# Hybrid pooling and latent-attention layer on 8 cores: loads, product order and engine shares ahead of the attention loop

### Which function is being tuned?

```python
shift, scale, gate = ada_params(c, ada_w, ada_b)          # silu(c) @ ada_w + ada_b, also for the context's c_ctx
hx = rms_norm(x, norm_g) * (1 + scale) + shift            # hc alike from ctx
ux, gpx, qax, kvax, gmx, mpx, mmx = split_in(hx @ w_in)
# queries and keys through low ranks (256 and 128), rotary part of 64; softmax over 1024 + 256 keys, 16 heads
attn = block_attention(q_nope, q_rope, [kn_x, kn_c], [kr_x, kr_c], [v_x, v_c])
# pooling mixer: 4 groups of 256 features, mean over windows of 2, 4, 8, 16 tokens, minus the token itself
pool = einsum(pooled(ux) - ux, w_pool) * pool_scale
y = (sigmoid(mp) * ((pool * silu(gp)) @ w_proj_pool) + sigmoid(mm) * ((attn * silu(gm)) @ w_proj_mla)) @ w_out
out = rms_norm(x + gate * y, final_g)
```

### Which lines change?

Token pieces get buffers of their own (`xa`, `xs`, laid over the later `qnope` and `whi`), and the first is loaded in two halves with a semaphore each. The window matrix is sent as int8 on the hardware queue and widened by GpSimd; the halo rows are sent as 16 rows, twice, into a zeroed buffer. Fewer warm-up matmuls run. The scale products follow the pooling sums pair by pair, token tile 1 is turned behind them, and the core's own tokens are turned later, into banks of `psS`. GpSimd forms the gained sums of the first two groups (`gtH0`), ScalarE those of the other two in new places. At the end of the front the last key tile comes ahead of the query product, the first branch is split around the turning of `qn`, its low half is shared by GpSimd and VectorE, and the latents are turned ahead of the rotary query product.

```diff
-WARM_UP = 30
-WARM_TOKENS = 18
-WARM_SCALE = 3
+WARM_UP = 28
+WARM_TOKENS = 11
-FIRST_PIECES = [("x", 0), ("scale", 0), ("scale", 1), ("scale", 2), ("scale", 3), ("x", 1), ("shift", 0), ("x", 2),
-                ("shift", 1), ("x", 3), ("shift", 2), ("x", 4), ("shift", 3), ("qa", 0), ("u", 0), ("qn", 0),
-                ("qn", 1), ("qr", 0), ("u", 1), ("kb", 0), ("u", 2), ("u", 3)]
+FIRST_PIECES = [("scale", 0), ("scale", 1), ("scale", 2), ("scale", 3), ("shift", 0), ("shift", 1), ("shift", 2),
+                ("shift", 3), ("qa", 0), ("u", 0), ("qn", 0), ("qn", 1), ("qr", 0), ("u", 1), ("kb", 0), ("u", 2),
+                ("u", 3)]
...
-    uses = [("kv", t) for t in range(NKT - 1)] + [("qa", 0), ("kv", NKT - 1)]
+    uses = [("kv", t) for t in range(NKT)] + [("qa", 0)]
...
         def x_tile(t):
-            return raw(("x", t // 2))[:, (t % 2) * D:(t % 2 + 1) * D]
+            home = xa if t < 2 else xs[:, t // 2 - 1, :]
+            return home[:, (t % 2) * D:(t % 2 + 1) * D]
...
+            def tokens(j):
+                sp.dma_start(xs[:, j - 1, :], k.xk[j]).then_inc(x_in[j + 1], 16)
...
                 if p == ("scale", 0):
-                    sp.dma_start(xh[0:HALO_ROWS, :], k.xh).then_inc(halo_in, 16)
+                    sp.dma_start(xa[:, 0:D], k.xk[0][:, 0:D]).then_inc(x_in[0], 16)
+                    sp.wait_ge(xh_zero, 1)
+                    for r in (0, LO_ROWS):
+                        sp.dma_start(xh[r:r + 2 * HALO, :], k.xh).then_inc(halo_in, 16)
+                    sp.dma_start(win8[:], k.win).then_inc(win_in, 16)
                 if p == ("scale", 2):
                     sp.dma_start(wkv[:], k.wkv).then_inc(kv_in, 16)
+                if p == ("scale", 3):
+                    sp.dma_start(xa[:, D:2 * D], k.xk[0][:, D:2 * D]).then_inc(x_in[1], 16)
+                if p[0] == "shift":
+                    tokens(p[1] + 1)
...
-            pool.dma_start(win[:], k.win).then_inc(win_in, 16)
+            pool.wait_ge(win_in, 16)
+            nc.gpsimd.tensor_copy(win[:], win8[:]).then_inc(win_rdy, 1)
             pool.wait_ge(wgL_rdy, 4)
+            for kt in range(KT):
+                nc.gpsimd.tensor_scalar(gtH0[:, :, kt, :], ws[:, 0:2, kt, :], gain[:, kt, 0:1], None, ALU.mult
+                                        ).then_inc(gtH_rdy, 1)
...
-            low(("u", 0))
-            low(("u", 1))
+            low_part(nc.gpsimd, ("u", 0), 2, 0, PW // 2).then_inc(lo_pool, 1)
...
+            low(("u", 1))
...
@@ TensorE
             ada(0)
             window(0)
             window(1)
-            turn_tokens(1, range(0, 1))
+            turn_rows(0)
             window(2)
             window(3)
-            turn_tokens(1, range(1, 2))
             ada(1)
-            turn_rows(0)
-            for kt in range(4, KT):
-                window(kt)
+            window(4)
+            window(5)
             turn_rows(1)
+            window(6)
+            window(7)
+            ada(2)
+            turn_tokens(1)
+            turn_rows(2)
+            pe.wait_ge(win_act, KT // 2)
+            pe.wait_ge(win_dve, KT // 2)
+            latents_of(0, range(0, 4))
+            ada(3)
+            latents_of(0, range(4, 6))
+            turn_rows(3)
+            latents_of(1, range(0, 6))
+            turn_tokens(2)
+            latents_of(0, range(6, KT))
+            latents_of(1, range(6, KT))
             turn_own(0)
             turn_own(1)
-            ada(2)
-            warm(WARM_SCALE)
-            turn_rows(2)
-            ada(3)
...
-            latents_of(0, range(0, 2))
-            turn_rows(3)
-            latents_of(0, range(2, 6))
-            latents_of(1, range(0, 6))
-            latents_of(0, range(6, KT))
-            latents_of(1, range(6, KT))
-            for t in range(2, NKT):
+            for t in range(3, NKT):
...
+            latents_of(NKT - 1)
+            pe.wait_ge(kvrow_rdy, 1)
...
             p = ("qa", 0)
...
-            latents_of(NKT - 1)
-
+            branch_in(0, range(0, 6))
             ps = w_bank(("qnT", 0))
...
+            branch_in(0, range(6, KT))
...
-            branch_in(0)
...
+            turn_latents()
             p = ("qr", 0)
...
-            turn_latents()
             branch_in(1)
```

More of the change, by code:

```diff
@@ L23 @@
 BF16 = mybir.dt.bfloat16
+I8 = mybir.dt.int8
 ACT = mybir.ActivationFunctionType
@@ L91 @@
 UNIT_PIECES = {"gm": 2, "gp": 2, "mp": 2, "mm": 2, "pp": 2, "pm": 1, "mix": 1, "wo": 4}
-RAW_KINDS = ("scale", "shift", "x", "qn", "qr", "kb", "mix", "gate")
+RAW_KINDS = ("scale", "shift", "qn", "qr", "kb", "mix", "gate")
 GATE_AFTER = {("gm", 3): 0, ("pm", 2): 1, ("pm", 3): 2, ("mm", 0): 3}
@@ L200 @@
 W_AT = {u: n for n, u in enumerate(W_USES)}
-W_BANK = [(n + (n > W_AT["o", PAIRS - 1]) + (n > W_AT["pm", 6])) % 2 for n in range(len(W_USES))]
+W_BANK = [(n + (n > W_AT["qa", 0]) + (n > W_AT["o", PAIRS - 1]) + (n > W_AT["pm", 6])) % 2 for n in range(len(W_USES))]
 def used_before(use):
@@ L303, in build_program @@
         wlo = sb("wlo", [P, NR, PW], F32R)
+        with ExitStack() as place:
+            xs = sb("xs", [P, NKT // 2 - 1, 2 * D], place=place)
         whi = sb("whi", [P, NH, PW], F32R)
+        with ExitStack() as place:
+            xa = sb("xa", [P, 2 * D], place=place)
         with ExitStack() as place:
@@ L331, in build_program @@
                 wg = sb("wg", [P, KT, KVW], place=first)
+                win8 = sb("win8", [P, 2, GROUPS * P], I8, first)
             cn = sb("cn", [P, NKT, KVL], place=place)
@@ L413, in build_program @@
         win_in = sem("win_in")
+        win_rdy = sem("win_rdy")
+        x_in = [sem(f"x_in{i}") for i in range(NKT // 2 + 1)]
         tab_in = sem("tab_in")
@@ L424, in build_program @@
         qa_low = sem("qa_low")
+        u0_low = sem("u0_low")
         half_ps = sem("half_ps")
@@ L553, in x_tile, with wait_x @@
         def x_tile(t):
-            return raw(("x", t // 2))[:, (t % 2) * D:(t % 2 + 1) * D]
+            home = xa if t < 2 else xs[:, t // 2 - 1, :]
+            return home[:, (t % 2) * D:(t % 2 + 1) * D]
+        def wait_x(eng, t):
+            eng.wait_ge(x_in[t if t < 2 else 1 + t // 2], 16)
         def bank(use):
@@ L600, in piece @@
                     kind, j = old = PIECES[i - NR]
[L601 to L606, removed]
+                    if kind == "gate":
                         sp.wait_ge(gate_used, 2 * (j + 1))
@@ L741, in window_out, with gained_window @@
                 copy(ws[:, :, kt, :], window_sums(kt)).then_inc(win_act, 1)
[L743 to L751, removed]
+            def gained_window(kt):
+                act.wait_ge(gtL_rdy, KT)
+                nc.scalar.activation(gtH1[:, :, kt, :], ws[:, 2:4, kt, :], ACT.Identity, scale=gain[:, kt, 0:1]
+                                     ).then_inc(gtH_rdy, 1)
             def latents_out(u):
@@ L767, in square @@
                 if t < NKT:
-                    wait_raw(act, ("x", t // 2))
+                    wait_x(act, t)
                     src = x_tile(t)
                 else:
-                    act.wait_ge(halo_in, 16)
+                    act.wait_ge(halo_in, 32)
                     rows = HALO_ROWS
@@ L815, in _ @@
             ada_rows(2)
+            turned_x(2)
             weights_high(2)
+            turned_x(3)
+            square(1)
+            root(1, 1, 3)
             ada_rows(3)
             weights_high(3)
-            for t in range(2, NKT):
+            for t in range(2, NKT - 1):
                 if t in SHIFT_AT:
@@ L824, in _ @@
                 square(t)
-                if t % 2:
+                if t == NKT - 2:
+                    root(t, 1, t + 2)
+                elif t % 2:
                     root(t - 1, 2, t + 2)
-                gained_window(0, t - 2)
-                for p in HIGH_AFTER.get(t, ()):
-                    high(p)
+            gained_window(0)
+            gained_window(1)
+            t = NKT - 1
+            ada_rows(7)
+            high(("qa", 0))
+            turned_x(2 * t)
             act.wait_ge(xrL_rdy, 1)
@@ L832, in _ @@
             copy(hTH[:], hT[:]).then_inc(hTH_rdy, 1)
-            high(("u", 0))
+            turned_x(2 * t + 1)
             act.wait_ge(kvb_ps, 1)
             copy(kvrow[:], psO[:, 0:KVW]).then_inc(kvrow_rdy, 1)
-            for kt in range(KT // 2):
-                gained_window(1, kt)
+            high(("u", 0))
+            square(t)
+            root(t, 1, t + 2)
+            gained_window(2)
+            gained_window(3)
             act.wait_ge(w_ps, W_AT["qa", 0] + 1)
@@ L841, in _ @@
                                  ).then_inc(qrms_rdy, 1)
-            for kt in range(KT // 2, KT):
-                gained_window(1, kt)
-            high(("u", 1))
+            gained_window(4)
+            gained_window(5)
             def query(n):
@@ L853, in _ @@
             nc.scalar.activation(lsq[:], kv[:, :, 0:KVL], ACT.Square).then_inc(lsq_rdy, 1)
+            act.wait_ge(lss_rdy, 1)
```

(148 more changed lines are left out.)

28 lines of the change are left out of this document (10 added, 18 removed).

### Where does the old version spend its time?

One profiled execution on the slowest core, in us unless ns is written; L12 is line 12 of the kernel. 1 busy time (PEld: TensorE's weight loads), 2 busy tenths in 40 slices (PEclk: granted clock), 3 DMA queues, 4 the chain that ended last, 5 costly groups with the idle time before them and its releaser, 6 DMA issues.

```text
span 339.9 us, 5141 instructions; the slowest of 8 cores (334.1 to 339.9 us)
## 1 busy us (share of the span) xinstructions
PE 315.2 (93%) x2004; PEld 273.0 (80%) x2004; DVE 226.9 (67%) x318; ACT 198.1 (58%) x272; POOL 153.2 (45%) x122
## 2 busy tenths in 40 slices
PE   8889899778997989999999999999999989899992
PEld 8766898668967878789789888898897979687781
DVE  1647577689887645856745646745539688878985
ACT  3744477673555956475764747556653655665543
POOL 2000640074799155961452445425325299077700
PEclk9979999978997999999999999999999999999997
DMA  7999987774499279956455553661570967763811
GB/s 165 315 320 258 322 281 270 249 252 149 167 285 247 108 244 281 297 173 246 135 184 207 183 207 139 247 231 39 226 280 0 303 255 221 305 238 135 308 64 62
DMA packets 11768, 73.04 MB, mean 215 GB/s; under 512 B 1568, under 2 KB 1696, under 8 KB 3552
## 3 DMA queue, kind: packets, MB, share of 16 engines
q1 hardware_dynamic: 11600, 72.18, 62.6%
q0 software_dynamic: 144, 0.52, 0.5%
HBM read 72.18 MB, written 0.52 MB: 214 GB/s over the span
## 4 chain that ended last, share of the span: by engine, by line
PE 67%; DVE 12%; DMA 7%; ACT 6%; issue 4%; POOL 3%; SPq 0%; DVEq 0%; ACTq 0%
PE psW L263 8%; PE psW L265 7%; PE psW L264 7%; PE psT L1407 7%; PE psW L1485 4%; DMA win<-in_win 4%; ACT whi L713 3%; POOL wlo L592 3%; PE psO L265 2%; PE psO L264 2%; PE psO L263 2%; PE psT L1623 2%; PE psS L1679 2%; PE psS L1678 2%; PE psS L1677 2%
## 5 line engine op out<-in xcount | busy, mean ns | idle before, releaser
L592 POOL TENSOR_TENSOR wlo<-wraw,whi 128x512 fp32r<-128x512 f32 x90 | 129.5, 1471 | 134.4 <-ACT whi L713 134.4
L713 ACT ACTIVATE whi<-wraw 128x2048 fp32r<-128x2048 f32 x41 | 78.1, 1914 | 15.1 <-DMA wraw<-in_stream 12.5
L592 DVE TENSOR_TENSOR wlo<-wraw,whi 128x2048 fp32r<-128x2048 f32 (+1 forms) x19 | 45.0, 2371 | 24.9 <-ACT whi L713 24.9
L991 DVE TENSOR_TENSOR ptL<-psT,ptH 128x512 fp32r<-128x512 f32 (+1 forms) x48 | 27.2, 595 | 20.9 <-ACT ptH L713 20.9
L263 PE MATMUL psW<-whi,hTH 128*128 128x512 f32 (+1 forms) x88 | 35.5, 403 | 4.8 <-POOL wlo L592 4.4
L713 ACT ACTIVATE ptH<-psT 128x512 fp32r<-128x512 f32 (+1 forms) x48 | 23.5, 525 | 19.8 <-PE psT L1407 19.8
L265 PE MATMUL psW<-whi,hTL 128*128 128x512 f32 (+1 forms) x88 | 34.2, 389 | 0.0
L264 PE MATMUL psW<-wlo,hTH 128*128 128x512 f32 (+1 forms) x88 | 34.1, 387 | 0.0
L1225 DVE TENSOR_REDUCE nmax<-psS 128x1 f32<-128x1280 f32 x16 | 23.8, 1490 | 12.8 <-PE psS L1680 12.8
L887 ACT ACTIVATE E<-psS,nmax 128x1280 f32<-128x1280 f32 x16 | 21.3, 1331 | 11.8 <-DVE nmax L1225 11.8
L263 PEld LDWEIGHTS psW<-whi,hTH 128*128 128x128 f32 x88 | 17.1, 194 | 9.6 <-POOL wlo L592 2.5
(11 more groups left out here) (225 smaller groups left out, 779.6 us busy)
## 6 DMA issues: line engine op xcount, KB each, us to landing
wraw<-in_stream SPq DMA_DIRECT2D x58, 1024.0 KB, 6.7
wraw<-in_xk SPq DMA_DIRECT2D x5, 1024.0 KB, 8.4
row<-in_rows SPq DMA_DIRECT2D x6, 256.0 KB, 7.3
wv<-in_wv SPq DMA_DIRECT2D x1, 1024.0 KB, 10.4
wkv<-in_wkv SPq DMA_DIRECT2D x1, 768.0 KB, 16.3
win<-in_win POOLq DMA_DIRECT2D x1, 512.0 KB, 12.8
gate<-in_gate_b SPq DMA_DIRECT2D x1, 512.0 KB, 11.3
xo<-in_xk SPq DMA_DIRECT2D x1, 512.0 KB, 7.1
```

The source lines that it names most:

```text
L592: last = engine.tensor_tensor(lo(p)[:, cols], raw(p)[:, cols], hi(p)[:, cols].bitcast(F32), ALU.subtract)
L713: return nc.scalar.activation(out, x, ACT.Copy, scale=scale)
L991: return tt(out, x, h.bitcast(F32), ALU.subtract)
```

### How fast was the old version?

| | |
|---|---|
| times, two runs | 340.85 and 356.14 us, median 348.5 |
| profiled execution | 341.67 us, its span 339.9 us |
| spans of the cores | 334.1 to 339.9 us, granted clock 0.974 to 0.986 |
| PE busy | 315.2 us (93%), 2004 matmuls |
| DVE busy | 226.9 us (67%) |
| ACT busy | 198.1 us (58%) |
| POOL busy | 153.2 us (45%) |
| DMA | 73.04 MB, mean 215 GB/s |
| chain that ended last | PE 67%, DVE 12%, DMA 7%, ACT 6%, issue 4%, POOL 3% |

### Did it help?

New time over old: 0.9836, so faster.

| | before | after |
|---|---|---|
| median of all runs | 342.67 us (10 runs) | 337.55 us (11 runs) |
| profiled execution, its span | 341.67, 339.9 us | 336.37, 334.6 us |
| ratio to before | | 0.9836, 95% interval 0.9805 to 0.9867 |
| spans of the cores, mean | 337.0 us | 331.3 us |
| first exponential of the attention loop, mean of the cores | 117.6 us | 112.3 us |

The two medians include executions in which one die ran at a lower clock; the ratio does not. It says 1.6% or 5.6 us of 341 us: faster, by less than 2%. The cores' mean gained 5.35 us by the first exponential and 5.7 us by the end, so the gain was made in the front, and the attention loop passed it on.

A forecast was written before the change was run, and what follows sets the result against it. The prediction took the front as bound by a nearly full, in-order TensorE. Its terms, 3.9 + 1 + 2 + 1 = 7.9 us at most, taken as 7, brought 340.9 us to about 334, range 328 to 342.

The forecast's parts named there:

- The forecast of 334 us, and more than 2% as the likeliest class: Whole kernel: about 334 us from 340.9; faster by over 2% given 0.52, within 2% 0.40, slower 0.08.
- Tokens 2 us sooner and sums at about 14, worth 3.9 us: Start: half the token piece first and int8 windows on the fast queue start the pooling sums 3.9 us sooner.
- Half-clock stretches and three warm-ups, worth 1 us: Pooling sums: half-clock stretches in them and three warm-up matmuls of 0.93 us should give 1 us more.
- The token loop gains nothing: Token loop: TensorE-bound, 19.70 of 20 us busy at clock 1.00, so it loses nothing and gains nothing.
- About 2 us from the waits at the end of the front and 1 from the order to the scores: End of the front: about 2 of 3.6 us of waits returned, and perhaps 1 us from the new order.
- What the front gains passes to the end: After 120 us: TensorE is busy throughout and almost nothing is edited, so the front's gain should reach the end.
- The way to the other side, loads crowding the scale pieces and 348 us: Pooling sums: weight loads crowd scale pieces and tokens, TensorE waits and loses clock, kernel takes 348 us; slower given 0.08.

### Why was the prediction partly right?

**The main cause.** The change took 5.6 us of 341 (ratio 0.9836). Two things made it: a new start (token buffers, first loads and order up to the token loop), which by itself took 4.3 us (0.9875), and a new end of the front (the last key tile ahead of the query product, and what goes with it), which by itself took 2.8 us (0.9917). Together they overlap by 1.5 us. Most of the gain at the start comes from the order of the work there. With the old order put back on all engines, and the gained sums on ScalarE again, the kernel took 0.9920 of the time before, with the new one 0.9845 (first loads as before in both): 2.6 us, or 1.9 us by the mean span of the cores. What the order removed can be seen in the token loop: TensorE's wait for VectorE to empty a bank was 1.14 us on every core with the old order and 0.20 to 0.21 us with the new one. These 0.9 us are the part that can be followed. Of the rest 0.8 us came between the token loop and the first scores (46.3 to 45.6 us, waits 6.9 to 6.2, means of the cores), and what is left up to 2.6 us is not placed. The order needs the token buffers of their own: with the loads paced as the shared ring had paced them TensorE waited 4.92 us for token tile 2, and the ratio was 1.001. The buffers by themselves pay nothing that can be resolved: with them but in the old order, and with the new end, the ratio was 0.9920, without them 0.9917. The other gain was made behind the token loop, and mostly not by shorter waits but by TensorE's clock, as far as the profiles can tell. The table has the means of the eight cores in one execution each.

| us | before | new end alone | new start alone | the change |
|---|---|---|---|---|
| pooling sums begin | 17.0 | 16.9 | 14.9 | 15.2 |
| from there to the last product of the token loop | 44.1 | 43.9 | 43.2 | 43.7 |
| from there to the first scores | 48.9 | 46.7 | 46.7 | 45.8 |
| TensorE's waits in this last stretch | 7.6 | 7.7 | 7.1 | 6.7 |
| granted clock, 58 to 112 us | 0.925 | 0.974 | 0.959 | 0.970 |

**The forecast of 334 us, and more than 2% as the likeliest class.** The measured time is 5.6 us below the time before, where 7 were taken off. The direction is right, the size is 1.4 us too large, and so the class was missed: it fell into within 2%, which had been given 0.40 against 0.52.

**Tokens 2 us sooner and sums at about 14, worth 3.9 us: mis-sized.** Half the piece landed 1.35 us sooner as a median of the cores (10.05 to 8.7) and 0.2 us sooner on the slowest (two different cores); the sums begin at 16.2 there, 15.2 as the median. The term measures 1.7 us at the sums and, with the first loads put back, 0.85 us at the first scores and 0.3 us, unresolved, in the time. The step failed in two ways. It took landing time to go with bytes. And it read the 1.97 us wait for the window matrix from the page of the slowest core: another core waited 0.4 us for it and the other six not at all. On five of these six VectorE's low half xhH ended only 0.14 to 0.19 us ahead of the sums, so an earlier window matrix alone could not have moved them.

**Half-clock stretches and three warm-ups, worth 1 us: not seen.** With fewer warm-ups in the old order there was no gain (0.9920 against 0.9917): where the three had stood TensorE now waited 0.50 us for ScalarE's `ada_row` on every core. The half clock among the sums did not go either. From 16 to 30 us one core had a granted clock of 0.88 before and three had it after, the slowest among them, where the first sums went 0.43 us apart at half clock and 0.23 at full. The Trainium skill has, in "TensorE: Matmul & The Clock Gate", Part 1, 426.7 ns from start to start at 1.2 GHz and 215.7 at 2.4 for back-to-back products 512 wide. The trace agrees at half clock, with its 0.43 us; at full clock its 0.23 us are a little above.

**The token loop gains nothing: nearly full, but a wait at its beginning was overlooked.** From 40 to 60 us TensorE was busy for 19.70 of 20 us before and for all 20 after. The missing 0.30 us were the tail of the wait of 1.14 us, most of which lay just ahead of that window, so the step read from the window missed it. The reordering between the sums and the loop, which removed all but 0.2 us of it, was not priced, though the diff shows it. That the total came out near is owed in part to this unpriced term standing in for the one that was too large: this much is luck.

**About 2 us from the waits at the end of the front and 1 from the order to the scores: near in sum, by another way, and with an interaction not foreseen.** The new end alone brought 2.8 us, but 1.3 once the start was new. The waits of 1.73 us for the shift and of 1.89 us for GpSimd's low half did go. In their place came others, the largest of 2.3 us ahead of the last key tile, since VectorE's list now has 2.33 us of the query weights' low half before the turned tile. With the new end alone TensorE waited as long as before from the token loop to the scores (7.7 us against 7.6, means of the cores), and yet the stretch was 2.2 us shorter. What changed is the granted clock. An estimate of what it cost, one minus the clock times the 54 us from 58 to 112, is about 4.0 us before, 1.4 us with the new end alone, 2.2 us with the new start alone and 1.6 us with both. It is an upper bound, as it counts time at half clock in which TensorE waited. By it the clock gave back up to 2.6, 1.8 and 2.4 us of the 2.2, 2.1 and 3.1 us by which the stretch got shorter. It also fits the overlap: each part alone wins back clock that the other wins back too (2.6 and 1.8 us make 4.4, but both together have 2.4).

All executions behind the ratios show the same: over the whole kernel the mean granted clock of a core was 0.983 before, 0.989 with the new end alone, 0.986 with the new start alone and 0.989 with both. With the new end alone the mean span of the cores fell by 1.9 us (336.4 to 334.5), and the same estimate, over the whole span, by 1.9 us too. With all of the query weights' low half on GpSimd it was 0.993 and the ratio 0.9809; the wait of 2.3 us fell to 1.2, but TensorE's waits from the loop to the scores made 6.9 us against 6.7, so this further gain, which the intervals do not resolve, looks like clock as well. What sets the clock back in this stretch stays open: no run changed it apart from the order, and TensorE was idle as long from 60 to 80 us with the clock at 0.83 (3.62 us) as at 1.00 (3.98 us).

The busy times of 58 to 86 us on core 0, before, with the new start alone, and after (us, PE, PEld, DVE, ACT, POOL, PEclk, DMA share, GB/s). The clock was 0.88 on all eight cores before, 0.94 on five of eight with the new start alone, and 0.94 on all after:

```profile
58.00:86.00 28.00, 21.93 (x166) 20.17 (x165) 21.66 (x35) 17.72 (x29) 11.88 (x8) 0.88 0.52 197
```

```profile
58.00:86.00 28.00, 23.83 (x197) 22.08 (x190) 24.00 (x36) 16.86 (x28) 17.27 (x11) 0.94 0.53 179
```

```profile
58.00:86.00 28.00, 22.53 (x184) 20.89 (x177) 24.29 (x38) 15.12 (x26) 13.12 (x11) 0.94 0.51 176
```

With the new end alone four of the eight had the full clock. Core 1, before and with the new end alone:

```profile
58.00:86.00 28.00, 23.47 (x180) 20.41 (x180) 22.35 (x42) 17.46 (x33) 10.22 (x6) 0.88 0.61 211
```

```profile
58.00:86.00 28.00, 21.47 (x183) 19.60 (x182) 24.43 (x38) 16.91 (x31) 12.43 (x10) 1.00 0.71 221
```

**What the front gains passes to the end: right.** 5.35 us at the first exponential, 5.7 us at the end, means of the cores.

**The way to the other side, loads crowding the scale pieces and 348 us, did not come.** On the slowest core TensorE waited 1.0 us for a scale piece ahead of the sums and for no other load up to 60 us, though the DMA share from 20 to 60 us was 0.98 to 1.01 on the eight cores. For GpSimd it did not wait between 58 and 112 us.

### What carries over to other kernels?

Look for waits just outside the window that seems full: here one of 1.14 us stood on every core ahead of a stretch with 19.70 us busy of 20, and a new order removed most of it. Judge a milestone by the work that still lies behind it: the first latent keys came 4.25 us sooner, the end of their loop 2.6. When a stretch gets shorter, compare its waits and its granted clock before the gain is put down to the waits: here they stayed at 7.6 and 7.7 us, and the clock rose from 0.925 to 0.974. Buffers that let loads run ahead are worth what the order they allow is worth, so ask for both together. Read a wait from all cores before it goes into a sum; one that stands on the slowest core alone may be missing on the others, whose times are close behind.

### What did the runs show of the hardware?

- At the start of a program with eight cores loading, halving the first token load did not halve its landing time. Token loads issued at about 1.65 us landed at 9.0 to 10.8 us for 1 MB and at 7.3 to 9.5 us for 512 KB. On the page's cores the first 12 us moved 198 GB/s before and 162 GB/s after; from 12 to 60 us it was 292 and 335. The 512 KB window matrix took 10.6 to 12.8 us from issue to landing on GpSimd's queue. The Trainium skill has, in "DMA: Bandwidth & Descriptors", Anatomy of one DMA, a fixed 2.0 us plus bytes at 436 GB/s for that queue, which by this page is an estimate of 3.2 us for 512 KB; with other loads in flight the measured time decides.
- The int8 matrix of 128x1024 landed 5.0 to 7.7 us after its issue, and GpSimd widened it to fp32r in 1.04 us. GpSimd's product of 128x256 float32 sums with a gain took 924 ns.
- TensorE's granted clock fell during a wait of 4.92 us (0.75 from 31.0 to 36.8 us), and after it, at 0.50, the next eight turns took 1.97 us instead of 1.05 to 1.09.
- The granted clock of one stretch differed between kernels that do nearly the same work in another order: from 58 to 86 us it was 0.88 on all eight cores before, 0.94 on all eight after, and 1.00 on four of eight with the new end alone.
